# Moving a recurrence tree beside the projections ahead of it, and its attention into a stage of head pairs

## The edit

`hg_f` now comes ahead of `sa_n`. The tree's levels are issued on TensorE at fixed places between the matmul groups of `sa_n` and `hg_n`, with the diagonal level first; VectorE does the selection rounds a few at a time, between index sums and then between levels. The tree's decay tile takes the place of x, which is written to DRAM after its last scaling and read back after the recurrence. The 32 single-head units, their functions and the products of zeros before the tree are gone; memory attention and selected attention now run as 16 steps (a pair of heads, a query tile) in the same form as the two attentions of the first block (`pair_step`, `pair_exp`, `pair_turn`, `pair_values`), after the recurrence.

```diff
-STREAM: ("sa_i", 1, 4), ("sa_n", 2, 4), ("hg_f", 2, 4), ("hg_n", 2, 4), ("sec_out", 2, 4)
+STREAM: ("sa_i", 1, 4), ("hg_f", 2, 4), ("sa_n", 2, 4), ("hg_n", 2, 4), ("sec_out", 2, 4)
...
+        lay_x = ExitStack()
+        G_E = sb(lay_x, "hg_decay", [P, 2, 4, T])
+        lay_x.close()
         X = sb(ctx, "x_tokens", [P, NT, D])
+        SPILL = nc.dram_tensor("x_spill", (P, NT, D), f32, kind="Internal").ap()
...
@@ SyncE @@
+            sp.wait_ge(sem("x_scaled"), 1)
+            sp.dma_start(SPILL[:, :, :], X[:, :, :]).then_inc(sem("x_spilled"), 16)
             load_block(CH["sa_n"], w2, [(0, 2048, 512)])
...
+            load_block(CH["sec_out"], w["w_out_2"][0], [(0, 0, 512)])
+            sp.wait_ge(sem("x_spilled"), 16)
+            sp.wait_ge(sem("hg_out"), 4)
+            sp.dma_start(X[:, :, :], SPILL[:, :, :]).then_inc(sem("x_back"), 16)
+            load_block(CH["sec_out"] + R, w["w_out_2"][0], [(0, 512, 512)])
...
@@ ScalarE, n counts the groups of sa_n or hg_n @@
+            def beside_sa(n):
+                if n == 1:
...
+                if n >= 4 and n < 7:
+                    hg_exp(n - 4)
+                if n in (5, 7):
+                    sa_squares((n - 5) // 2)
+            def beside_hg(n):
+                if n in (0, 1):
+                    sa_squares(2 + n)
+                if n in (0, 1, 3, 4, 6, 7):
+                    hg_exp(3 + (0, 1, 3, 4, 6, 7).index(n))
+                if n in (5, 6):
+                    for k in range(4 * n - 20, 4 * n - 16):
+                        sa_feature(k)
...
+            for s in range(SEC_FIRST, SEC_FIRST + MEM_UNITS + SA_UNITS + 2):
+                pair_exp(s, SEC_FIRST, SEC_FIRST + MEM_UNITS + SA_UNITS)
...
@@ VectorE @@
+                if n >= 8:                              # beside the index sums
+                    top_rounds(0, range(n - 8, n - 7))
+                if n % 12 == 11:
+                    take_hg(n // 12)
...
+            top_rounds(1, range(5))
...
+            dve.wait_ge(sem("x_spilled"), 16)
             differences(0)
+            top_rounds(1, range(5, 8))
...
+            differences(1)
             mixed(0)
+            products(NL)
+            top_rounds(1, range(8, 11))
+            for l in range(NL):
+                mixed(l + 1)
+                products(l)
+                if l + 2 <= NL:
+                    differences(l + 2)
+                if l == NL - 1:
+                    dve.sem_inc(sem("hg_buffer_free"), 1)
+                if l < 2:
+                    top_rounds(1, range(11 + 3 * l, min(14 + 3 * l, 16)))
+                else:
+                    top_rounds(2, range((16 * l - 32) // 5, (16 * l - 16) // 5))
...
+            mixed(NL + 1)
...
@@ TensorE @@
-            keep_clock(7, W_RES)
...
-            keep_clock(7, W_HG)
...
+            def beside_sa(g, at):                       # group g, ahead of output at
+                if (g, at) == (4, 2):
+                    level(NL)
+                if (g, at) == (5, 2):
+                    level(0)
+                if (g, at) == (7, 0):
+                    level(1)
+            def beside_hg(g, at):
+                if (g, at) == (0, 2):
+                    level(2)
+                if (g, at) == (2, 0):
+                    level(3)
+                if (g, at) == (3, 2):
+                    level(4)
+                if (g, at) == (4, 2):
+                    for k in range(4):
+                        sa_turn(k)
+                if (g, at) == (5, 2):
+                    level(5)
+                if (g, at) == (6, 0):
+                    for k in range(4, 8):
+                        sa_turn(k)
+                if (g, at) == (7, 0):
+                    level(6)
...
@@ TensorE, after the chunk states and hg_out @@
+            def sec_scores(s):
+                p, q, n = s // 4 - SEC_FIRST // 4, step_tile(s), step_width(s)
+                b = p % 2
+                queries, keys = (M_Q[:, b, :], M_K[:, b, :]) if p < 2 else (S_QK[:, b, :], S_QK[:, 2 + b, :])
+                pe.wait_ge(sem("pair_probs"), 2 * (s - 1))
...
+                for h in range(2):
+                    one = mm(PS[:, 2 * (s % 2) + h, 0:n], queries[rows_of(h), P * q:P * q + P],
+                             keys[rows_of(h), 0:n], start=True, stop=p < 2, skip_group_check=True)
...
+            for s in range(SEC_FIRST, SEC_FIRST + MEM_UNITS + SA_UNITS + 3):
+                if s < SEC_FIRST + MEM_UNITS + SA_UNITS:
+                    sec_scores(s)
+                if SEC_FIRST + 2 <= s < SEC_FIRST + MEM_UNITS + SA_UNITS + 2:
+                    if s == SEC_FIRST + 2:
+                        pe.wait_ge(sem("hg_gated"), 2)
+                    pair_turn(s - 2)
+                if s >= SEC_FIRST + 3:
+                    if s == SEC_FIRST + 3:
+                        pe.wait_ge(sem("hg_gated"), 4)
+                    pair_values(s - 3, lambda h, t, k=s - 3: sec_value(k, h, t))
             keep_clock(0, W_HGO)
             features("sec_y")
```

More of the change, by code:

```diff
@@ L65 @@
 OUT_CHUNKS = NF // 2
-UNITS = {"sa": 0, "mem": 16, "end": 32}
-FOX_UNITS, ODD_UNITS = 16, 64
+FOX_UNITS, ODD_UNITS, MEM_UNITS, SA_UNITS = 16, 64, 8, 8
+SEC_FIRST = FOX_UNITS + ODD_UNITS
 SNAKE = ((0, 0), (0, 1), (1, 1), (1, 0)), ((0, 1), (0, 0), (1, 0), (1, 1))
@@ L428, in _ @@
             load_block(CH["sa_i"], w2, [(0, 2816, 512)])
+            for i in range(2):
+                load_block(CH["hg_f"] + R * i, w2, [(0, 512 * i, 512)])
+            sp.wait_ge(sem("x_scaled"), 1)
+            sp.dma_start(SPILL[:, :, :], X[:, :, :]).then_inc(sem("x_spilled"), 16)
             load_block(CH["sa_n"], w2, [(0, 2048, 512)])
@@ L721, in features, with pair_exp @@
                     nc.scalar.activation(dst, PS[:, 4 + k % 4, 0:n], ACT.Identity, scale=scale).then_inc(act_high, 1)
[L723 to L733, removed]
+            def pair_exp(s, first, last):
                 k = s - 2
-                if k >= 0 and (k >= FOX_UNITS or last == FOX_UNITS):
+                if k >= first:
                     act.wait_ge(sem("pair_turned"), 2 * k + 2)
@@ L787, in sa_squares @@
                     src, t, a = heads[n]
[L788 removed]
+                    dummy = G_S[:, n % 14 // 4, n % 4 // 2, HD * (n % 2):HD * (n % 2) + HD]
+                    last = nc.scalar.activation(dummy, src[:, t, a:a + HD], ACT.Square,
                                                 accum_out=SS[:, n:n + 1])
@@ L937, in _ @@
             split_ahead("sa_i")
[L939 to L954, removed]
+            for n in range(2 * R):
+                relus(n)
+                high(CH["hg_f"] // R + 1, n // R, n % R)
             NL = len(HALVES)
@@ L964, in hg_exp @@
                                      ACT.Exp).then_inc(sem("hg_exp"), 1)
[L966 to L972, removed]
+            def beside_sa(n):
+                if n == 1:
+                    act.wait_ge(sem("hg_abs"), 1)
+                    nc.scalar.activation(G_B[:, :, :], G_B[:, :, :], ACT.Exp, scale=-1.0)
+                    nc.scalar.drain()
+                    nc.scalar.activation(G_B[:, :, :], G_B[:, :, :], ACT.Ln, bias=1.0).then_inc(sem("hg_ln"), 1)
+                if n == 2:
+                    act.wait_ge(sem("hg_logf"), 1)
+                    nc.scalar.activation(G_F[:, 4:8, :], G_F[:, 4:8, :], ACT.Sigmoid, scale=-1.0)
+                    nc.scalar.activation(G_F[:, 0:4, :], G_F[:, 0:4, :], ACT.Silu).then_inc(sem("hg_qk"), 1)
+                if n >= 4 and n < 7:
+                    hg_exp(n - 4)
+                if n == 4:
+                    nc.scalar.activation(G_X[:, :, :], G_B[:, :, P - 1::P], ACT.Exp).then_inc(sem("hg_lasts"), 1)
+                if n in (5, 7):
[8 more added lines that the diff above has]
+                        sa_feature(k)
+            for i in range(2):
+                split_and_take("sa_n", i, S_N[:, :, 512 * i:512 * i + 512], beside_sa, ACT.Identity, "sec")
+            for i in range(2):
+                split_and_take("hg_n", i, G_N[:, :, 512 * i:512 * i + 512], beside_hg, (ACT.Identity, ACT.Silu)[i], "sec")
             for h in range(4):
@@ L1073, in residual @@
                 features(first, gain, range(4, NK))
[L1075 to L1091, removed]
-                        v.reciprocal(RSUM[:, four], SUM[:, four])
-                        v.drain()
-                        take_head(j, four, PS[:, O[j % len(O)], 0:4 * HD].rearrange("p (q d) -> p q d", q=4))
             def pair_step(s0, steps, s, take_pair):
                 def maximum(h):
-                    n = P * step_tile(s) + P
+                    n = step_width(s)
                     bank = PS[:, 2 * (s % 2) + h, 0:n]
                     dve.wait_ge(sem("pair_scores"), 2 * s + h + 1)
-                    if s0:
+                    if s0 == FOX_UNITS:
                         v.tensor_tensor_reduce(bank, bank, AB[SNAKE[(s - s0) // 16 % 2][s // 4 % 4][1]][:, h, T - n:T],
@@ L1372, in _ @@
             for t in range(NT):
```

(160 more changed lines are left out.)

182 lines of the change are left out of this document (46 added, 136 removed).

## The computation

```python
h = rmsnorm(x, norm_mix)
hq, hf, hi, hg, sq, sk, sv, iq, ik, iw, mq = split_in(h @ w_in)

def hgrn2_mix(q, f_logit, i, g, lb, out_gain):      # lb is 0 here
    log_f = log_sigmoid(f_logit); k = sigmoid(-f_logit); qf = silu(q)
    def step(S, (qc, kc, vc, gc)):                  # chunk by chunk
        b = cumsum(gc)                              # over the chunk's tokens
        o = einsum((qc * exp(b)), S)
        A = einsum('bhtk,bhtsk,bhsk->bhts', qc, exp(causal(b_t - b_s)), kc)
        o = o + A @ vc
        S = exp(b_last) * S + (kc * exp(b_last - b)).T @ vc
    return rmsnorm(o, out_gain) * silu(g)

def dsa_mix(q, k, v, iq, ik, iw):                   # one block of 128 queries
    q, k = rmsnorm(q), rmsnorm(k)
    score = einsum('bqh,bqhs->bqs', iw, relu(iq . ik)); causal mask
    idx = top_k(score, 128)
    return softmax(q . k[idx] / 8, causal) @ v[idx]

def mem_mix(qm, mem_n, w_kv):
    km, vm = split(mem_n @ w_kv)
    return softmax(rmsnorm(qm) . rmsnorm(km) / 8) @ vm

x = x + concatenate([o_hg, o_sa, o_mem]) @ w_out
x = x + swiglu_ffn(rmsnorm(x))                      # then the block's output
```

## The kernel as it stood

| | |
|---|---|
| measured time, median of 3 | 1539.08 us (1537.42 to 1544.77) |
| profiled execution | 1537.5 us, span 1535.7 us |
| TensorE busy | 1477.5 us (96%) |
| VectorE, ScalarE, GpSimd busy | 613.1, 584.2, 604.8 us |
| projection matmul (L1634, tokens stationary) | x704, mean 401 ns |
| granted clock in slices 27 to 30 of 40, tenths | 8, 8, 7, 8 (9 elsewhere) |
| DMA busy in slices 26 to 29, tenths | 0, 0, 0, 0 |

### Profiler output for the unedited kernel

How to read it: one execution, slowest core, us unless ns; L and a number is a source line. 1 busy time by engine, 2 the same in 40 slices (tenths; PEclk the granted TensorE clock), 3 DMA queues, 4 the chain that set the end, 5 groups by cost and what they waited for, 6 DMA issues and landing times.

```text
span 1535.7 us, 20350 instructions
## 1 busy us (share of the span) xinstructions
PE 1477.5 (96%) x7638; PEld 1192.1 (78%) x7649; DVE 613.1 (40%) x1173; ACT 584.2 (38%) x1125; POOL 604.8 (39%) x328
## 2 busy tenths in 40 slices
PE   5999999999999999999999999989899999999999
PEld 4887877888788778888877778667788888888887
DVE  1114104722522346666145678676713233223000
ACT  5113232623224356665243636322324334343110
POOL 3753542754347333332342373100134444344441
PEclk9999999999999999999999999887899999999999
DMA  7543521023235300020231232100022332332230
GB/s 197 112 92 99 119 94 50 2 69 91 69 120 144 94 28 29 29 91 8 76 99 55 76 96 83 42 1 0 1 69 83 96 96 93 99 96 92 87 122 29
DMA packets 78111, 116.06 MB, mean 76 GB/s; under 512 B 8416, under 2 KB 41360, under 8 KB 77904
## 3 DMA queue, kind: packets, MB, share of 16 engines
q1 hardware_dynamic: 75808, 110.02, 25.0%
q0 software_dynamic: 2208, 4.98, 1.2%
q10 hardware_dynamic: 16, 0.00, 0.0%
HBM read 112.86 MB, written 2.10 MB: 75 GB/s over the span
## 4 chain that ended last, share of the span: by engine, by line
PE 78%; issue 7%; POOL 4%; DVE 4%; ACT 3%; DMA 1%; DVEq 1%; another core or an unknown queue 1%; POOLq 1%; SPq 0%; ACTq 0%
PE psum L1634 19%; PE psum L1636 19%; PE psum L1635 19%; PE psum L1679 4%; POOL weight_low L462 3%; PE psum L1646 3%; PE psum L1666 3%; PE psum L2046 2%; PE psum L1613 1%; PE psum L1812 1%; PE psum L1987 1%; PE psum L1799 1%; PE psum L1758 1%; PE psum L2018 1%
## 5 line engine op out<-in xcount | busy, mean ns | idle before, releaser
L462 POOL TENSOR_TENSOR weight_low<-weight_raw,weight_high 128x1024 fp32r<-128x1024 f32 x188 | 454.2, 2420 | 593.9 <-ACT weight_high L677 290.0
L1634 PE MATMUL psum<-act_ring,weight_high 128*128 128x512 f32 x704 | 282.1, 401 | 0.6 <-issue 0.4
L1636 PE MATMUL psum<-act_ring,weight_low 128*128 128x512 f32 x704 | 278.4, 395 | 0.0
L1635 PE MATMUL psum<-act_ring,weight_high 128*128 128x512 f32 x704 | 277.7, 394 | 0.0
L677 ACT ACTIVATE weight_high<-weight_raw 128x1024 fp32r<-128x1024 f32 x104 | 110.0, 1060 | 388.8 <-PE psum L1636 379.6
L1634 PE MATMUL psum<-weight_high,act_ring 128*128 128x512 f32 x480 | 194.9, 406 | 2.9 <-DVE odd_k L1268 2.3
L1635 PE MATMUL psum<-weight_low,act_ring 128*128 128x512 f32 x480 | 191.1, 398 | 0.0
L1636 PE MATMUL psum<-weight_high,act_ring 128*128 128x512 f32 x480 | 190.9, 398 | 0.0
L1636 PEld LDWEIGHTS psum<-act_ring,weight_low 128*128 128x128 f32 x704 | 132.6, 188 | 33.9
L1634 PEld LDWEIGHTS psum<-act_ring,weight_high 128*128 128x128 f32 x704 | 132.8, 189 | 31.7 <-issue 0.6
L1635 PEld LDWEIGHTS psum<-act_ring,weight_high 128*128 128x128 f32 x704 | 132.7, 189 | 31.1
(11 more groups left out here) (339 smaller groups left out, 2283.6 us busy)
## 6 DMA issues: line engine op xcount, KB each, us to landing
weight_raw<-in_w_ffn_in SPq DMA_DIRECT2D x88, 256.0 KB
weight_raw<-in_even_w_in SPq DMA_DIRECT2D x32, 512.0 KB
weight_raw<-in_w_in SPq DMA_DIRECT2D x24, 512.0 KB
weight_raw<-in_w_ffn_out SPq DMA_DIRECT2D x22, 512.0 KB
weight_raw<-in_odd_w_in SPq DMA_DIRECT2D x20, 512.0 KB
weight_raw<-in_even_w_out SPq DMA_DIRECT2D x8, 512.0 KB
weight_raw<-in_odd_w_in SPq DMA_DIRECT2D x16, 256.0 KB
weight_raw<-in_odd_w_out SPq DMA_DIRECT2D x8, 512.0 KB
```

The lines of the kernel that those rows point to most:

```text
L462: nc.gpsimd.tensor_tensor(WL[:, r], RAW[:, r], WH[:, r].bitcast(f32), ALU.subtract).then_inc(split_ready, 1)
L1634: mm(bank, hi_l, hi_r, start=start, stop=False, skip_group_check=True)
L1635: mm(bank, hi_l, lo_r, start=False, stop=False, skip_group_check=True)
L1636: return mm(bank, lo_l, hi_r, start=False, stop=stop, skip_group_check=True)
```

## On the chip

The kernel now needs 1.3% less time.

The changed kernel takes 1519.01 us (median of 4, 1518.26 to 1520.36) against 1538.79 us before: 0.9865 of it, 95% interval 0.9838 to 0.9892. That is faster, by 20 us where 38 were forecast; 1519.01 lies one microsecond above the forecast range of 1484 to 1518. The profiled execution took 1518.5 us (span 1516.6).

A forecast was written before the change was run, and what follows sets the result against it. Bound by a 141 us tail that no projection covers: 141 us go, 30 + 17 + 50 + 6 = 103 us come, small waits offset, so 38 us of gain and 1501 us, range 1484 to 1518 us.

The forecast's parts named there:

- the levels' own price: Beside the two projections: 8 levels of 4 heads at 0.94 us cost TensorE 30 us at the full clock.
- parking the activations x in DRAM: Moving x out and back: two transfers that nothing waits for, so no cost.
- the waits at the levels: Beside the projections: handoffs vanish behind 9.6 us matmul groups; about 5 us of small waits are offset by others that go.
- VectorE's selection rounds: 26.9 us of maxima and as much of replacements fit on VectorE beside some 180 us of projections.
- The rival: VectorE with its selection rounds 6 us late at each of eight levels: 48 us back, about 1549 us; slower 0.04.
- the attention: After the recurrence: 16 steps of head pairs, at least 39 us, taken as 50 for unsplit fp32 score products.
- filling and emptying: Around the 16 attention steps by head pairs: 6 us added.
- The end of the recurrence: Between the tree and the attention by pairs: stays exposed, 17 us.

## Afterwards

### Why the prediction was half right

**The main cause.** The kernel got faster by 20 us because the eight levels of the recurrence tree, each a round of VectorE, ScalarE and TensorE, left a tail in which TensorE had no steady work, and now run beside projections: from the last projection to the output's transposes it went from 142.6 to 78.5 us, while the projections with the levels in them grew from 159.5 to 203.2. With all levels put back behind the projections and the attention by pairs kept, the kernel took 1534.3 us, no different from before (ratio 0.9999, interval 0.9966 to 1.0033), and a level cost 7.9 us of VectorE and ScalarE in the open. The gain fell 18 us short of the forecast: some 14 of them lie in the projections with the levels, some 4 behind.

**Right: the levels' own price.** 30 us of TensorE at the full clock were forecast. With most of what GpSimd does beside the tree, the splits of the weights, left out, the eight levels' matmuls took 29.9 us, and the projections and the levels 188.4 us, 28.9 more than the projections alone before. Right too that parking the activations x in DRAM costs nothing: TensorE and VectorE show no wait for either transfer.

**Wrong: the waits at the levels.** This is the step that failed. The forecast had the handoffs to VectorE and ScalarE vanish behind 9.6 us groups of projection matmuls and VectorE's selection rounds fit beside 180 us of projections, with 5 us of small waits offset by others that go. The projections came out 13.7 us longer than that: two waits of 5.2 and 5.9 us, and some 3 us in the levels and transposes, which took 32.4 us with these waits and 29.1 without them. Two things were off. First the pace: 24 matmuls of a mean of 401 ns were taken to last 9.6 us, but they overlap, and the chain has one every 0.23 to 0.24 us, 5.6 us a group; most levels lie one and a half groups apart, so with its own 3.6 us a level was due about every 12 us, not 14 and more. That alone cost nothing: at the same pace, with most of GpSimd's splits left out, both waits are gone. Second, and this is what cost the time, VectorE was slower there than it had been in the tail, where GpSimd did little: an instruction of the tree that reads two tiles in SBUF and starts during GpSimd's subtraction of the weights' low part waits for its end (1.2 us alone, 3.2 to 3.4 us then). Three such differences, 6.3 us longer together than alone, stand ahead of the first wait, and a scaling of 7.5 us that takes 3.4 without the splits ahead of the second. Cutting that subtraction to 16 of 512 columns beside the tree took 19.8 us off five groups of VectorE instructions (6.6 + 3.9 + 3.2 + 4.1 + 2.0), took away the two waits, and brought the kernel to 1500.3 us. The Trainium skill, SBUF — State Buffer, Who interferes with whom and Summary: rules for kernel authors, says that a VectorE instruction with two SBUF inputs contends with a GpSimd instruction that reads SBUF, and that the second to start blocks fully until the first is done. The trace agrees: each of the three long differences lasts the rest of its split and 1.1 us. The maxima of the selection, with one input, kept their 0.62 us in both kernels. One input is no safeguard by itself: the last selection mask, which reads fp32 and writes bf16, took 2.54 us beside a split and 0.45 with the splits cut.

**The rival.** That VectorE merely had too much to do with the selection rounds was the strongest other reading, and the prediction's own way to a slower kernel. What speaks against it is the run with the splits cut: all 48 rounds in place, and neither wait left. Leaving out 16 of the 48 rounds, 23.4 us of VectorE, says less. The projections still took 202.3 us, but the first wait lies ahead of these rounds, and at the second VectorE then waited 5.6 us for a power on GpSimd. VectorE is close to full there, 172 of 198 us, so it is likely that lost time shows on TensorE because the rounds leave little slack; no run shows that.

**Wrong twice, and offset: the attention.** 50 us were forecast for 16 steps of the attention by head pairs, and 6 for filling and emptying, and the changed kernel took 52.7 us from 1034.87 to 1087.59. That looks right, but by luck. It ran from 1035 to beyond 1065 us at a granted clock of 0.50, the 1.2 GHz level: TensorE had done 4.45 us of work from 1010 to 1020 us while it waited for VectorE's last rounds and the transposed keys, and 1.10 us from 1030 to 1035 while it waited for the first exponentials, behind VectorE's gating of the recurrence's output. With products of zeros, which only keep TensorE at work, in those two waits the clock stayed at 2.4 GHz, a step of the memory attention took 2.06 us instead of 3.80, the attention 37.5 us (1034.07 to 1071.56), and the kernel 1501.0 us. So the steps were priced too dear, and the half clock took the difference. Which of the two waits brings it stays open: with 16 selection rounds left out the first was gone and the second unchanged, and the clock was at 0.66 for one stretch of 5 us and then at 1.00. Nor need it come each time: one execution of the kernel with the splits cut, and no zeros, took 1485.0 us at a mean granted clock of 0.991, 15 us less than the others; where in it the clock was higher isn't shown. The end of the recurrence, forecast at 17 us, took 23.9 us from the key transposes (1010.98) to 1034.87; 5.5 us of that is a wait for VectorE ahead of the chunk states, behind four rounds and the blocked mask, and it wasn't in the sum.

The splits cut and the zeros put in together gave 1488.4 us, 30.6 us under the changed kernel. The prediction's 1501 us thus took neither loss into account, and its too dear price of the attention hid part of both.

### What to carry to other kernels

Work that moves beside a stage meets that stage's other engines: look which VectorE instructions there run while GpSimd works, those that read two tiles in SBUF first, and price them at the length that they have in that stage, not in the one they leave. Take the pace of pipelined matmuls from successive starts in the chain, never from the mean length of one. When filler for the clock is taken out, read the granted clock of whatever follows the next waits; here two stretches with little work were followed by thirty microseconds at half the clock.

### What the hardware showed that was not expected

- From 1035 to 1065 us of the changed kernel TensorE shows 5.00 of 5 us busy in every stretch and was granted 0.50 all that time; the clock rose only from 1065 to 1070. With zeros ahead of it the same instructions kept 1.00. The Trainium skill, TensorE: Matmul & The Clock Gate, What's actually happening, calls the throttled state the default and activity what releases it; here TensorE counts as busy throughout and the clock stayed low for 30 us, so the busy time of a profile doesn't tell the clock.
- A low clock elsewhere shifts whole executions: from 560 to 600 us the first block's attention had a granted clock of 0.96 in one profile and 0.66 in another of the same code, and what came after began 9 us later.
- GpSimd's power over 128x56 values took 10.2 us, and VectorE waited 5.6 us for it (10.3 us there) once the selection rounds ahead of it were gone.
